# Feed-forward stages: the down products of nine of eleven pairs as seven block products, gate and up in three passes of 256 columns

### What is the reference?

```python
def swiglu(x, w_gate_up, w_down):
    g, u = jnp.split(x @ w_gate_up, 2, axis=-1)
    return (jax.nn.silu(g) * u) @ w_down

def second_block(x, ...):
    h = x
    for i in range(DEPTH_2):
        h = h + 0.5 * swiglu(rms_norm_2(h, norm_ffn1[i]), ffn1_w_gate_up[i], ffn1_w_down[i])
        hn = rms_norm_2(h, norm_mix[i])
        ...
        h = h + mix
        h = h + 0.5 * swiglu(rms_norm_2(h, norm_ffn2[i]), ffn2_w_gate_up[i], ffn2_w_down[i])
    return rms_norm_2(h, final_norm)
```

### Which lines change?

A pair's down product is a 256 x 256 block by a 256 x 1024 block. In the first nine pairs it is now made from seven products of 128 x 128 by 128 x 512 instead of eight, on sums and differences of the blocks (the Winograd form of Strassen's method). VectorE makes four sums of hidden blocks (`s_1` to `s_4`) and four of weight blocks (`mix`) and the low parts of all of them; ScalarE makes the high parts. Seven PSUM banks hold the seven products. Six of them add up over the nine pairs; the seventh shares bank 2 of `tb` with the gate and up tiles, and VectorE adds it to SBUF after each pair (`apart_add`). That leaves banks 2 and 3 of `tb` for gate and up, which are now made one tile of 128 hidden columns by 256 rows at a time, by three matmuls of 256 columns for each step, and are copied out by ScalarE. After the ninth pair the products are copied out and joined; the last two pairs use the plain product. The diff, cut to its core; the removed bodies of the ScalarE and VectorE parts are those of the functions printed above:

```diff
-        f_act, f_hid, f_gate, f_up, f_bg, f_bu, f_sum = [cut(512 * i, 512) for i in range(7)]
+        f_act, f_hid, f_gate, f_up, f_bg, f_bu, f_sum = [cut(512 * i, 512) for i in (0, 1, 3, 4, 5, 6, 7)]
+        f_eight = cut(512, 8, P)
+        mix = cut(4096, CH)
+        parted = [cut(6144 + 512 * i, 512) for i in range(8)]
...
+        SEVEN_OF = [(A_12, "raw", B_21), (A_11, "raw", B_11), (S_4, "raw", B_22), (A_22, "mix", T_4),
+                    (S_1, "mix", T_1), (S_2, "mix", T_2), (S_3, "mix", T_3)]
+        SEVEN_BANK = [tb[:, 2, :], acc[:, 0, :], acc[:, 1, :], acc[:, 2, :], acc[:, 3, :], tb[:, 0, :], tb[:, 1, :]]
...
+        def seven_products(pe, f, c, t, i=0, first=False, last=False):
+            s = c % SPLIT
+            pe.wait_ge(lo_done, c + 1 + RAW * i)
+            for m, (a, of, b) in enumerate(SEVEN_OF):
+                if m == 3:
+                    pe.wait_ge(mixes_lo, SEVEN * f + 1 + t + 2 * i)
+                if m == 0:
+                    pe.wait_ge(tiles_out, 4 * (PAIRS_B - 1) * f + 4 * t + 3 + 8 * i)
+                if first and m == 5:
+                    pe.wait_ge(up_sum, f + 1)
+                a_hi, a_lo = [hid_seven[part][:, a * P:(a + 1) * P] for part in range(2)]
+                part = slice(512 * b, 512 * b + 512)
+                b_hi, b_lo = (w_hi[:, s, part], w_lo[:, s, part]) if of == "raw" else (mix_hi[:, part], mix_lo(b, s))
+                pe.matmul(SEVEN_BANK[m], a_hi, b_hi, start=first or m == 0, stop=False)
+                pe.matmul(SEVEN_BANK[m], a_lo, b_hi, start=False, stop=False)
+                ins = pe.matmul(SEVEN_BANK[m], a_hi, b_lo, start=False, stop=last or m == 0)
+                if m == 0:
+                    ins.then_inc(apart_done, 1)
+            ins.then_inc(chunk_used, 1)
+        def tile_bank(u):
+            return tb[:, 2 + u, 0:SEQ]
+        def tiles(pe, c, i, free):
+            pe.wait_ge(hi_done, c + 1 + RAW * i)
+            s = c % SPLIT
+            for u in range(2):
+                free(u)
+                for kt in range(KT):
+                    at = kt * SEQ + u * P
+                    for part in range(2):
+                        pe.matmul(tile_bank(u), w_hi[:, s, at:at + P], xT[:, kt, part, :], start=(kt, part) == (0, 0), stop=False)
+                if u == 0:
+                    pe.wait_ge(lo_done, c + 1 + RAW * i)
+                for kt in range(KT):
+                    at = kt * SEQ + u * P
+                    last = pe.matmul(tile_bank(u), w_lo[:, s, at:at + P], xT[:, kt, 0, :], start=False, stop=kt == KT - 1)
+                last.then_inc(chunk_used if u else tile_done, 1)
...
         def ffn_pe(pe, f, c, n):
-            base, bg = HT[("ffn", f)], BG[("ffn", f)]
             up(pe, c, UP_FIRST, after=x_ready(pe, n))
-            up(pe, c + 1, UP_1)
+            up(pe, c + 1, UP_0)
             if n != BRIDGE + 1:
                 spread(pe, n, acc[:, 3, 0:SEQ])
-            def turn(i, first=False):
+            def ups(i, j, first=False):
+                out_ = 4 * (PAIRS_B - 1) * f + 4 * j
+                def gate_free(u):
+                    if not first:
+                        if u == 0:
+                            pe.wait_ge(apart_out, SEVEN * f + j + 2 * i)
+                        else:
+                            pe.wait_ge(tiles_out, out_ + 8 * i)
+                def up_free(u):
+                    pe.wait_ge(tiles_out, out_ + 1 + u + 8 * i)
+                tiles(pe, c + 2 + 3 * j, i, gate_free)
+                if first and n == BRIDGE + 1:
+                    spread(pe, n, acc[:, 3, 0:SEQ])
+                tiles(pe, c + 3 + 3 * j, i, up_free)
+            def products(i, j, first=False, last=False):
+                pe.wait_ge(hid_l, PAIRS_B * f + 1 + j + 2 * i)
+                seven_products(pe, f, c + 4 + 3 * j, j, i, first, last)
+            ups(0, 0, first=True)
+            pe.wait_ge(*when("rb", n))
+            products(0, 0, first=True)
+            ups(0, 1)
+            products(0, 1)
+            with pe.Fori(1, SEVEN // 2) as i:
                 for j in range(2):
-                    if not (first and j == 0):
-                        pe.wait_ge(hid_p, bg + 1 + j + 2 * i)
-                    up(pe, c + 2 + 3 * j, UP_0, i)
-                    if n == BRIDGE + 1 and first and j == 0:
-                        spread(pe, n, acc[:, 3, 0:SEQ])
-                    pe.wait_ge(hid_v, base + 1 + j + 2 * i)
-                    up(pe, c + 3 + 3 * j, UP_1, i)
-                    if first and j == 0:
-                        pe.wait_ge(*when("rb", n))
-                    pe.wait_ge(hid_lo, base + 1 + j + 2 * i)
-                    down(pe, c + 4 + 3 * j, j, i, first=first and j == 0)
-            turn(0, True)
-            repeat(pe, (PAIRS_B - 1) // 2, f == 2 * DEPTH_B - 1, turn, 1)
-            pe.wait_ge(hid_lo, base + PAIRS_B)
-            down(pe, c + CHUNKS_FFN - 1, (PAIRS_B - 1) % 2, last=True, before_last=flip_lower(pe, n),
-                 by_tile=f == 2 * DEPTH_B - 1)
+                    ups(i, j)
+                    products(i, j)
+            i = SEVEN // 2
+            ups(i, 0)
+            products(i, 0, last=True)
+            ups(i, 1)
+            pe.wait_ge(hid_l, PAIRS_B * f + SEVEN + 1)
+            pe.wait_ge(*when("parted", (f, 6)))
+            down(pe, c + 4 + 3 * SEVEN, 0, first=True)
+            pe.wait_ge(hid_l, PAIRS_B * f + PAIRS_B)
+            down(pe, c + CHUNKS_FFN - 1, 1, last=True, before_last=flip_lower(pe, n), by_tile=f == 2 * DEPTH_B - 1)
...
+            def gate_tile(j, u, i):
+                if u == 0:
+                    act.wait_ge(tile_done, 2 * (PAIRS_B - 1) * f + 2 * j + 1 + 4 * i)
+                    act.wait_ge(gate_in, PAIRS_B * f + 1 + j + 2 * i)
+                else:
+                    used(act, c + 2 + 3 * j, i)
+                act.activation(f_sum[:, u * SEQ:(u + 1) * SEQ], tile_bank(u), ACT.Copy).then_inc(tiles_out, 1)
...
+            def product_parts(t, i=0):
+                k = c + 4 + 3 * t
+                act.wait_ge(raw_full[k % RAW], 16 * (k // RAW + 1) + 16 * i)
+                act.wait_ge(chunk_used, k - SPLIT + 1 + RAW * i)
+                act.activation(w_hi[:, k % SPLIT, 512:CH], raw[:, k % RAW, 512:CH], ACT.Copy).then_inc(hi_done, 1)
+                act.wait_ge(mixes, SEVEN * f + 1 + t + 2 * i)
+                act.activation(mix_hi, mix, ACT.Copy).then_inc(mixes_hi, 1)
+                act.wait_ge(sums, SEVEN * f + 1 + t + 2 * i)
+                act.activation(hid_seven[0], f_eight[:, 1:8, :].rearrange("p b t -> p (b t)"), ACT.Copy).then_inc(hid_h, 1)
...
+            low(0, f_bg, up_part(None, 0, 1))
             split_hi(act, c, SPLIT)
-            low_up(0, 1)
-            split_hi(act, c, 1 + SPLIT)
+            low(1, f_bu, up_part(0, 0, 1))
             spread_act(act, n, "ffn")
             gate(0)
+            product_parts(0)
+            def turn(i, j):
+                gate_tile(j, 0, i)
+                gate_tile(j, 1, i)
+                split_hi(act, c, 2 + 3 * j + SPLIT, i)
+                gate(j + 1, i)
+                up_tile(j, 0, i)
+                up_tile(j, 1, i)
+                split_hi(act, c, 3 + 3 * j + SPLIT, i)
+            def whole(i, j):
+                turn(i, j)
+                product_parts(j + 1, i)
+            whole(0, 0)
+            whole(0, 1)
+            with act.Fori(1, SEVEN // 2) as i:
+                for j in range(2):
+                    whole(i, j)
...
+            i = SEVEN // 2
+            turn(i, 0)
+            split_hi(act, c, 4 + SPLIT, i)
+            hidden_plain(SEVEN, 0)
+            for m in range(1, 4):
+                part_out(m)
+            gate_tile(1, 0, i)
+            for m in range(4, 7):
+                part_out(m)
+            gate_tile(1, 1, i)
+            split_hi(act, c, 2 + 3 + SPLIT, i)
+            gate(2, i)
+            up_tile(1, 0, i)
+            up_tile(1, 1, i)
+            split_hi(act, c, 3 + 3 + SPLIT, i)
+            hidden_plain(SEVEN + 1, 1)
+            split_hi(act, c, 4 + 3 + SPLIT, i)
...
+            def hidden(k, i=0, seven=True):
+                if k == 0:
+                    dve.wait_ge(up_sum, f + 1)
+                else:
+                    dve.wait_ge(tiles_out, 4 * (PAIRS_B - 1) * f + 4 * k + 8 * i)
+                dve.wait_ge(gated, PAIRS_B * f + 1 + k + 2 * i)
+                if k:
+                    dve.wait_ge(hid_l, PAIRS_B * f + k + 2 * i)
+                dve.tensor_tensor(f_hid, f_up, f_act, ALU.mult).then_inc(hid_f, 1)
+                if seven:
+                    at = 1 + k + 2 * i
+                    b_21, b_11, b_22, b_12, s_1, s_2, s_3, s_4 = [f_eight[:, b, :] for b in range(8)]
+                    dve.wait_ge(hid_f, PAIRS_B * f + at)
+                    dve.tensor_tensor(s_1, b_21, b_22, ALU.add).then_inc(sum_1, 1)
+                    dve.tensor_tensor(s_3, b_21, b_11, ALU.subtract)
+                    dve.wait_ge(sum_1, SEVEN * f + at)
```

(214 more changed lines are left out.)

### Where does the old version spend its time?

The page is one execution under the profiler, slowest core; times in us unless marked ns, Lnnn a source line. Parts: engine busy times, 40 slices in busy tenths (PEclk is TensorE's granted clock), DMA queues, the critical chain, the costliest instruction groups (busy, mean ns, idle before and its releaser), DMA issues.

```text
span 2575.3 us, 38154 instructions
## 1 busy us (share of the span) xinstructions
PE 2561.0 (99%) x14868; PEld 2226.6 (86%) x14868; DVE 1670.1 (65%) x1798; ACT 1398.7 (54%) x1673; POOL 90.0 (3%) x66
## 2 busy tenths in 40 slices
PE   9999999999999999999999999999999999999998
PEld 9888898888889988888898888888888888898887
DVE  7765687656766566666666766666766666665765
ACT  7644576446545654454466544545654454465544
POOL 4000000001000000000000000000000000000000
PEclk9999999999999999999999999999999999999999
DMA  7455444554555345555543555554345555543551
GB/s 292 147 196 195 167 158 180 192 184 174 210 188 181 138 149 193 183 185 188 195 160 119 196 188 187 184 191 180 131 156 196 184 181 190 195 154 115 192 194 66
DMA packets 63785, 454.37 MB, mean 176 GB/s; under 512 B 7120, under 2 KB 7376, under 8 KB 9280
## 3 DMA queue, kind: packets, MB, share of 16 engines
q1 hardware_dynamic: 62496, 449.60, 48.3%
q0 software_dynamic: 896, 3.05, 0.3%
q10 hardware_dynamic: 288, 0.22, 0.0%
HBM read 451.79 MB, written 1.05 MB: 176 GB/s over the span
## 4 chain that ended last, share of the span: by engine, by line
PE 97%; DVE 1%; ACT 1%; issue 0%; DMA 0%; SPq 0%; ACTq 0%; DVEq 0%
PE tb L522 28%; PE tb L527 15%; PE acc L306 10%; PE acc L307 10%; PE acc L308 10%; PE acc L272 3%; PE acc L274 2%; PE acc L275 2%; PE acc L522 1%; PE acc L932 1%; PE tb L341 1%; PE acc L934 1%; PE acc L933 1%; PE acc L1032 1%; PE acc L1033 1%; PE acc L1034 1%
## 5 line engine op out<-in xcount | busy, mean ns | idle before, releaser
L211 DVE TENSOR_TENSOR w_lo<-raw,w_hi 128x2048 fp32r<-128x2048 f32 x415 | 951.5, 2295 | 293.4 <-ACT w_hi L204 292.8
L204 ACT ACTIVATE w_hi<-raw 128x2048 fp32r<-128x2048 f32 x424 | 810.4, 1913 | 310.3 <-PE acc L308 275.1
L522 PE MATMUL tb<-xT,w_hi 128*128 128x512 f32 x3168 | 792.2, 392 | 0.0
L522 PEld LDWEIGHTS tb<-xT,w_hi 128*128 128x128 f32 x3168 | 576.4, 189 | 108.6 <-DVE big L717 0.3
L527 PEld LDWEIGHTS tb<-xT,w_lo 128*128 128x128 f32 x3168 | 432.1, 190 | 31.1
L527 PE MATMUL tb<-xT,w_lo 128*128 128x256 f32 x3168 | 441.7, 282 | 0.0
L306 PE MATMUL acc<-w_hi,cat 128*128 128x512 f32 x1024 | 402.5, 393 | 0.0
L307 PE MATMUL acc<-w_hi,cat 128*128 128x512 f32 x1024 | 399.8, 390 | 0.0
L308 PE MATMUL acc<-w_lo,cat 128*128 128x512 f32 x1024 | 398.7, 389 | 0.0
L308 PEld LDWEIGHTS acc<-w_lo,cat 128*128 128x128 f32 x1024 | 192.3, 188 | 41.1
L306 PEld LDWEIGHTS acc<-w_hi,cat 128*128 128x128 f32 x1024 | 192.7, 188 | 38.8 <-DVE cat L728 2.7
(11 more groups left out here) (359 smaller groups left out, 2979.5 us busy)
## 6 DMA issues: line engine op xcount, KB each, us to landing
raw<-in_stream SPq DMA_DIRECT2D x425, 1024.0 KB, 4.8
h<-in_x SPq DMA_DIRECT2D x4, 256.0 KB, 5.1
raw<-in_stream SPq DMA_DIRECT2D x2, 512.0 KB, 6.2
xn<-in_gates POOLq DMA_DIRECT2D x2, 512.0 KB, 7.3
gain<-in_gains POOLq DMA_DIRECT2D x2, 512.0 KB, 5.3
out<-xn SPq DMA_DIRECT2D x2, 512.0 KB, 3.0
cst<-in_consts SPq DMA_DIRECT2D x1, 768.0 KB, 16.0
big<-in_pT POOLq DMA_DIRECT2D x2, 256.0 KB, 5.5
```

Of the source, the lines that this page charges most:

```text
L204: act.activation(w_hi[:, k % SPLIT, :], raw[:, k % RAW, :], ACT.Copy).then_inc(hi_done, 1)
L211: dve.tensor_tensor(w_lo[:, k % SPLIT, :], raw[:, k % RAW, :], w_hi[:, k % SPLIT, :], ALU.subtract).then_inc(lo_done, 1)
L522: return pe.matmul(bank, w_hi[:, c % SPLIT, at:at + P], xT[:, kt, :, :].rearrange("p a t -> p (a t)"), start=first, stop=last)
```

### What were the times without the change?

| | |
|---|---|
| time, median of 3 runs | 2577.47 us (2577.07 to 2577.74) |
| time of the profiled execution | 2577.09 us |
| its span | 2575.3 us |
| TensorE busy (matmuls) | 2561.0 us, 99% |
| VectorE busy | 1670.1 us, 65% |
| ScalarE busy | 1398.7 us, 54% |
| GpSimd busy | 90.0 us, 3% |
| TensorE clock granted | 0.999 of full speed |
| read from memory | 451.79 MB, 176 GB/s |
| share of TensorE in the chain that ended last | 97% |
| the twenty-microsecond stretch 1540 to 1560, inside a feed-forward stage | TensorE 20.00, VectorE 12.32, ScalarE 8.56 us busy |

### What was expected?

TensorE was taken to bound the kernel, busy without a gap inside a feed-forward stage. Own work -23, waits at stage starts +28 and +5, stage ends +8 gave +18 us: 2594 us forecast, range 2566 to 2625.

### Faster or slower?

Change in run time: +1.2%.

| | before | after |
|---|---|---|
| time, median | 2577.36 us (2577.07 to 2577.74, 4 runs) | 2608.25 us (2606.36 to 2610.32, 4 runs) |
| ratio | 1 | 1.012, 95% interval 1.0108 to 1.0132 |
| profiled execution, its span | 2577.09, 2575.3 us | 2608.24, 2606.4 us |
| granted TensorE clock, mean | 0.999 | 0.991 |
| TensorE busy | 2561.0 us | 2558.8 us |

The change makes the kernel 30.9 us slower (2608.25 - 2577.36), where 2594 us were forecast.

What follows compares the result with a forecast made beforehand.

Steps and rivals of the forecast that it cites:

- TensorE's own work: Over the eight feed-forward stages, matmuls saved less the cost of smaller pieces: shrinks by about 23 us.
- The waits at the start: At each stage's start TensorE waits for the gate tiles' banks: 3.5 us per stage, 28 in all, some 5 more in the first.
- The seven products: In nine down products per stage, three matmuls of 512 columns fewer each: 6.2 us saved a stage, 50 us in eight.
- The pieces of 256 columns: In gate and up passes, a chunk takes 5.75 us, 0.17 more, on 20 chunks of 8 stages: 27 us more.
- The steady loop: In the loop over pairs, VectorE needs about 15.4 us in a period of 16.3 us: just fits, no wait expected.
- The end of a stage: At each stage's end the joins of the parts delay the last hidden pair by about 1 us, 8 us in all.

### Why was the prediction right, and where it was short?

**The main cause.** The change made the kernel slower, 2608.25 us against 2577.36, because TensorE waits at the start of each of the eight feed-forward stages, 32.0 us in all, and in seven of them TensorE then runs for a while at 1.2 in place of 2.4 GHz. The new form did shorten TensorE's own work, by 17 us; the waits and the half clock cost 48. With ScalarE's instructions at the stage's start and VectorE's in each pair of the seven products put in another order, and none added or taken away, the waits fell from 32.0 to under 6 us, the clock rose from 0.991 to 0.998, and the kernel took 2570.32 us, less than before (ratio 0.9973, 0.9962 to 0.9983).

**The waits at the start: right.** The prediction followed one chain: the up tiles share two PSUM banks with the gate tiles, and ScalarE copies these out only after the hidden sums of pair 0, which hang on VectorE's gate step, weight mixes and low part. It gave 3.5 us per stage and 5 more in the first, 33 us. The view of waits shows 32.0 us in eight waits, 8.6 of them in the first stage and 3.2 to 3.5 in each of the others. Summing an in-order queue from rows of the kernel before was good to 0.3 us per stage here.

**What it did not see: a second lock behind the first.** With the gate tiles copied out early and nothing else changed, the kernel took 2614.94 us. TensorE then waited about as long, 30.3 us in eight waits at the first block product and 4.2 us once at the up tiles. The bank of that product held an up tile; its copy stands behind the Silu, and that behind a gate step that VectorE does after 2.6 us of mixes. With VectorE's order alone changed the kernel took 2607.83 us, with the same 32.0 us of waits as in the changed kernel. Both locks had to be opened.

**The clock: not in the sum.** The forecast was a loss of 17 us and the measured one is 31, so the direction and the path were right and the size was short. The term that the prediction lacked is the half clock that comes with the waits. With the restarts after the waits it comes to 16 us, while the time ended 14 us above the forecast of 2594 us (its terms add up to 2595); the other misses, 5 us less saved on TensorE's own work, 1 us less of waits and 7 us less at the stages' ends, nearly cancel. After the 3.2 us wait, sixteen matmuls of 256 columns took 2.96 us instead of 1.92, and the granted clock of that stretch of 20 us was 0.91. Over the stages 1.2 GHz held for about 41 us; the 31 of them outside the waits are worth some 14 us. The kernel before with a wait of 2.1 us at the same place (5.9 in the first stage) and nothing of the change grew by 29.4 us on 20.7 us of waits, its clock 0.996. So a wait of TensorE cost more than its length also without the block products and their load on VectorE. The Trainium skill, page "TensorE: Matmul & The Clock Gate", gives for a stretch at half clock a penalty of half its length (section "Terms"); the matmuls here lost a little less, 44% (0.213 against 0.120 us for 256 columns).

**The seven products: right, a little over-sized.** The forecast was 50 us saved, measured 46: nine products a stage went from 5.47 to 4.83 us. The forecast took off three matmuls at 0.230 us each, 0.69 us a product. But the 24 matmuls of a down product came 0.228 us apart before (5.47 / 24), and the 21 of the new form come 0.230 apart (4.83 / 21), so the saving is 0.64 us. Why they come a little slower was not looked into.

**The pieces of 256 columns: right.** Forecast +27 us, in the trace +28. In the kernel before, cutting seven of eight wide matmuls of these chunks into two added 26.2 us with no new wait and the clock at 0.999. The columns are the same; two pieces cost 0.240 us where one whole costs 0.230. In the changed kernel the pieces took back three fifths of what the seven products had saved. The Trainium skill, page "TensorE: Matmul & The Clock Gate", has a fixed cost of about 2.5 ns for each matmul at full clock (section "Wait — 56ns, not 53.3ns?"). These traces show 0.120 us for 256 columns and 0.230 for 512, so by the measurement a piece more costs about 10 ns here, where each matmul has a weight load of its own, and the 26.2 us on 2240 more matmuls make 12 ns. That is four to five times the page's figure, and the measurement decides.

**The steady loop: right.** VectorE had 18.52 of 20 us in hand and TensorE did not wait there; seven products and two chunks took 16.33 us, as forecast.

**The end of a stage: over-sized.** The joins were to delay the last hidden pair by 1 us a stage, 8 us in all. The plain down products at the end took 0.18 us more in each of seven stages (9.99 against 9.81 us), 1.3 us in all: VectorE had the last hidden pair ready nearly in time.

### What carries over to other kernels?

When the load of an in-order engine grows beside a full TensorE, write down its queue for the start of a stage too, not only for the loop: the copy that frees a PSUM bank must stand ahead of work that nobody waits for yet, and behind one such wait the next may stand (either order alone gained nothing here, both together 37.9 us). Count a wait of some microseconds on TensorE as more than its length, since the clock may fall during it or after it (29.4 us for 20.7 us of waits). Fewer block products pay only as far as they don't force the other matmuls into smaller pieces: 46 us were saved here, and 28 given back for that alone.

### What did the runs show of the hardware that was not expected?

A wait of 2.1 us on TensorE was followed by the lower clock in some stages and not in others of the same execution (0.91 against 1.00 in two stretches of 20 us around equal waits); it was so in three of the seven stages with this wait. Half speed that falls on a wait costs nothing. With the wait moved from the tiles to the products the time at 1.2 GHz stayed at 41 us, but 36 of them lay outside the waits in place of 31. That is part of the 6.7 us by which that kernel was slower; 2.5 us more of waits are another.
